# A streaming encoder layer: the sample tile moved to third place, and the transposes of the closing row blocks behind the next output projection

### Which function is being tuned?

```python
def layer(h, p, conv_hist, pool_hist, pos, ...):
    hn = rmsnorm(h, g_mix)
    proj = hn @ w_in                                   # 1024 -> 3072
    hA, bA, cA, zA, vB, zB = jnp.split(proj, [...], axis=-1)
    yA, new_conv = short_conv_mixer(hA, bA, cA, zA, conv_hist, conv_w, conv_b)
    yB, new_pool = pooling_mixer(vB, zB, pool_hist, pos, pool_w, pool_scale)
    h = h + jnp.concatenate([yA, yB], axis=-1) @ w_out # 1024 -> 1024
    gate = jax.nn.sigmoid(rmsnorm(h, g_ple) @ w_ple_gate)
    h = h + (p @ w_ple) * gate
    return h, new_conv, new_pool
# then a final rmsnorm. Prompt: 2 x 16384 new frames; sample: 32 streams x 32 frames with cached history.
```

### What was edited?

The sample tile becomes the third tile (steps 8 to 11), so that the last tile is a prompt tile. Its four row blocks have their output projections in steps 36 to 39, where there are no input projections any more. In the steps from 37 on, TensorE first does the output projection of row block w_at[n], then the transposes of the row block before it, then that one's gate and embedding matmuls; the transposes leave the end of the step before. The PSUM bank list follows the same order, and the SyncE program leaves out input loads that its preamble already has (q up to 9). The other engines' programs keep their order.

```diff
-    SPOS = NPS
+    SPOS = 2
...
             if n == NU:
                 use_bank(("M", n - 1), (v_m, n))
+            if n > NU:
+                if n in w_at:
+                    q = w_at[n]
+                    for hf in range(2):
+                        use_bank(("W", q, hf), (v_add, 2 * q + hf + 1))
+                use_tr(("O", w_at[n - 1]), (v_oT, w_at[n - 1] + 1))
...
-            if n in w_at:
+            if n in w_at and n <= NU:
                 q = w_at[n]
...
-            if n in w_at:
+            if n in w_at and n < NU:
                 use_tr(("O", w_at[n]), (v_oT, w_at[n] + 1))
...
                 if n == NU:
                     pool_mm(n - 1)
+                if n > NU:
+                    if n in w_at:
+                        wout(w_at[n])
+                    o_transposes(w_at[n - 1])
                 if n in g_at:
                     gate(g_at[n])
                     ple(g_at[n])
...
-                if n in w_at:
+                if n in w_at and n <= NU:
                     wout(w_at[n])
...
-                if n in w_at:
+                if n in w_at and n < NU:
                     o_transposes(w_at[n])
...
                     for q in norm_at.get(n + 1, []):
-                        load_xn(q)
+                        if q > 9:
+                            load_xn(q)
```

### What does the profiler show before the change?

One profiled execution on the slowest core, in us unless ns is written; L12 is line 12 of the kernel. 1 busy time (PEld: TensorE's weight loads), 2 busy tenths in 40 slices (PEclk: granted clock), 3 DMA queues, 4 the chain that ended last, 5 costly groups with the idle time before them and its releaser, 6 DMA issues.

```text
span 746.0 us, 11754 instructions; the slowest of 8 cores (736.1 to 746.0 us)
## 1 busy us (share of the span) xinstructions
PE 658.3 (88%) x3515; PEld 319.0 (43%) x3584; DVE 370.1 (50%) x612; ACT 348.8 (47%) x565; POOL 282.2 (38%) x310
## 2 busy tenths in 40 slices
PE   0288848699999999999999999999999999998873
PEld 0133323244444444444444444444444444454531
DVE  0366753345545555555545555455555554545432
ACT  0532354355555555555555555555555444444432
POOL 0326620442264225522453235422642254225232
PEclk9997988899999999999999999999999999999997
DMA  6479935722123121222132223222311121113201
GB/s 204 155 208 307 320 118 185 282 85 85 54 97 125 62 84 65 112 84 86 63 122 73 85 84 114 84 87 85 113 58 56 58 85 58 58 58 89 67 31 56
DMA packets 32525, 80.26 MB, mean 108 GB/s; under 512 B 12480, under 2 KB 13248, under 8 KB 32464
## 3 DMA queue, kind: packets, MB, share of 16 engines
q1 hardware_dynamic: 32464, 79.51, 31.6%
HBM read 62.02 MB, written 17.48 MB: 107 GB/s over the span
## 4 chain that ended last, share of the span: by engine, by line
PE 79%; DMA 5%; issue 4%; DVE 3%; ACT 3%; SPq 3%; POOL 2%; DVEq 0%; POOLq 0%; ACTq 0%
PE PB L347 41%; PE PB L400 16%; PE PB L388 14%; PE TR L353 4%; PE PB L414 4%; DMA icnt_sb<-icnt 2%; DMA th<-w_in 1%; SPq L981 1%; DMA xo<-xp 1%; POOL xo L869 1%; PE PB L375 1%; DVE winb L745 1%; DMA xo<-w_out 1%; ACT th L498 1%; SPq L952 0%
## 5 line engine op out<-in xcount | busy, mean ns | idle before, releaser
L347 PE MATMUL PB<-hnT,winb 128*128 128x512 bf16 (+1 forms) x1718 | 370.8, 369 | 9.2 <-DVE hnT L638 8.1
L347 PEld LDWEIGHTS PB<-hnT,winb 128*128 128x128 bf16 x1728 | 163.0, 100 | 191.6 <-issue 25.1
L818 POOL TENSOR_TENSOR st<-st,nh 128x1 f32<-128x1 f32 x99 | 54.3, 549 | 259.6 <-DVE st L620 136.6
L400 PE MATMUL PB<-wgb,hbT 128*128 128x512 bf16 x496 | 117.5, 389 | 8.6 <-DVE hbT L645 6.3
L388 PE MATMUL PB<-woutb,yT 128*128 128x512 bf16 x501 | 117.9, 379 | 2.2 <-DVE yT L738 0.8
L869 POOL TENSOR_TENSOR xo<-xo,th 128x1024 f32<-128x1024 f32 x33 | 77.7, 2354 | 55.1 <-DVE th L659 50.0
L652 DVE TENSOR_TENSOR xo<-PB,xo 128x512 f32<-128x512 f32 x66 | 45.6, 692 | 69.2 <-PE PB L388 68.4
L400 PEld LDWEIGHTS PB<-wgb,hbT 128*128 128x128 bf16 x528 | 51.3, 100 | 65.6 <-issue 13.0
L388 PEld LDWEIGHTS PB<-woutb,yT 128*128 128x128 bf16 x528 | 51.4, 98 | 62.4 <-issue 1.2
L505 ACT ACTIVATE th<-PB,st 128x512 f32<-128x512 f32 x66 | 45.4, 687 | 65.2 <-PE PB L400 60.4
L681 DVE TENSOR_TENSOR UP<-PB,UP 128x512 f32<-128x512 f32 x32 | 22.2, 692 | 91.7 <-PE PB L347 91.7
(11 more groups left out here) (81 smaller groups left out, 597.6 us busy)
## 6 DMA issues: line engine op xcount, KB each, us to landing
xn<-xp SPq DMA_DIRECT2D x32, 512.0 KB, 5.2
xo<-xp SPq DMA_DIRECT2D x32, 512.0 KB, 3.8
yp<-xo SPq DMA_DIRECT2D x32, 512.0 KB, 2.6
xo<-w_in SPq DMA_DIRECT2D x12, 512.0 KB, 8.8
yT<-w_in SPq DMA_DIRECT2D x8, 512.0 KB, 6.7
pin<-ppT SPq DMA_DIRECT2D x8, 512.0 KB, 4.9
xo<-w_out SPq DMA_DIRECT2D x5, 512.0 KB, 5.3
xo<-w_gate SPq DMA_DIRECT2D x5, 512.0 KB, 7.7
```

The costliest lines, as they stand in the source:

```text
L347: mm = e.matmul(dst[:, 0:n], lhsT=winb[:, k, ch * 128:(ch + 1) * 128], rhs=src[:, k, 0:n], start=(k == 0), stop=(k == 7))
L400: mm = e.matmul(b[:, :], lhsT=hbT[:, k, :], rhs=wgb[:, k, hf * 512:(hf + 1) * 512], start=(k == 0), stop=(k == 7))
L818: e.tensor_tensor(out=col, in0=col, in1=nh[:, :], op=ALU.pow).then_inc(done, 1)
```

### What were the times without the change?

| | |
|---|---|
| time, median of 3 runs (lowest to highest) | 750.18 us (749.25 to 750.26) |
| the profiled execution's own time | 747.57 us |
| its span on the slowest core (all 8: 736.1 to 746.0) | 746.0 us |
| TensorE matmuls busy | 658.3 us, 88% of the span |
| VectorE, ScalarE, GpSimd busy | 370.1, 348.8, 282.2 us |
| share of the chain that ended last: TensorE, DMA, VectorE, ScalarE | 79%, 5%, 3%, 3% |

### What happened to the run time?

The edit cost 2.2% of the run time.

With the sample tile third and the transposes moved behind the next output projection, the kernel takes 766.18 us (median of 4 runs, 765.46 to 766.73) against 749.71 us before (median of 4, one run more than in the table above): a ratio of 1.0222, 95% interval 1.0204 to 1.0240, or 16.5 us more. The profiled execution itself took 765.91 us, with a span of 764.4 us on the slowest core (core 5), against 747.57 and 746.0 us before. Some executions fall into a slower state, in which the cores of one die show a lower granted clock; the times here are those of the others.

The account below looks back on a forecast made before the run. TensorE has hardly a gap from about 160 us to step 32, so its waits elsewhere count: 15 more at the end, 0 to 4 in early steps, up to 2 back, taken as +15: 765 us, range 758 to 771.

Parts of the forecast that it names:

- new cost at the end: End, from step 36: four row blocks without input projections cost 20 us where one cost 5, so 15 more.
- the short steps: Sample's four short steps, moved to third place: TensorE's 7.6 us idle stays or grows by up to 4.
- the start: Step 4 loses one norm ahead of the cast; its 6.7 us wait for hb may shorten by about 2.
- The price per row block: Closing row blocks: first pays 1.7 us for the copy, two about 5 each, last about 8.5 without output projection.
- The chain and its length: After each gate: tanh, gated add (2.35 us), square, cast release the next transposes; 1.92 us waiting, copy 1.67 more.
- 16.7 us of waiting: Kernel before, from step 36 on: TensorE idle for 32.5 - 15.8 = 16.7 us.
- The clock: Closing row blocks: 1.3 of about 5 us is clock; first matmuls after waits took 0.45 us, about twice full-clock time.

### Why was the prediction right?

The forecast was 765 us, as 15 us of new cost at the end, 0 to 4 in the short steps and up to 2 back at the start (at the middles of the two small ranges that is 16, not the 15 it used); 766.18 us was measured, 16.5 more than before.

**Main cause: with a prompt tile last, four row blocks instead of one run their output part without input projections around them, and in that stretch ScalarE and VectorE, which run in program order, both put a row block's cast and copy behind the gated add and squares of the row block before.** TensorE waits, its clock falls, and the end costs 16.7 us beyond the work that moved there: 10.8 of it are pauses, most of the rest slower matmuls. Moving the add, the cast and the copy of the closing row blocks ahead on the two engines, with nothing else changed, took the kernel from 766.18 to 751.75 us. Moving the add and the cast alone, which leaves VectorE's copy behind the final norm, gave 765.96 us: 8.9 us of waiting for the cast went, and the waits for the copy grew from 5.9 to 16.7 us. The Trainium skill, page "TensorE: Matmul & The Clock Gate", section "Architectural detail: the array is 16× 32×32, not 1× 128×128", says that ScalarE's and VectorE's queues are strict FIFO; both runs agree with it. With both moved, the kernel is still 4.0 us above the 747.78 us of the kernel before in the same session; what these are made of was not tested.

**The price per row block.** The forecast gave 1.7 us to the first closing row block, 5 each to the next two and 8.5 to the last, 20 in all, against 5 for the one block before. Measured on core 5: 1.2 us for the first; then waits of 1.77 for the cast and 1.63 for the copy with a gate 2.95 us too long, waits of 1.77 and 1.64 with a gate 1.69 too long, waits of 5.35 and 1.43 with a gate 1.92 too long; with transposes that were 0.3 to 0.5 us slower that is about 22. The chain and its length were right. The reading that ScalarE's cast alone releases the next block was half of it: VectorE held it as well, which the timeline of before doesn't show, since a wait names only the engine that came last. The forecast also read 16.7 us of waiting into the end of the kernel before; 10.2 of them lie behind TensorE's last matmul, which ended at 735.8 of 746.0 us. Its sum didn't use that figure.

**The clock.** The forecast added 1.3 us of slow matmuls to each closing row block but the first. It was 1.7 to 2.9, and it went with the waits: when the cast and the copy were moved ahead, a closing row block had one wait of 1.1 to 2.4 us in place of two of 1.4 to 5.4, and all gates took 3.61 us.

**The short steps.** 0 to 4 us more was forecast, because the next tile's norms now share these steps. On core 5 they grew by 3.1 us: 1.8 are the transposes of norms that lie in these steps now, and TensorE's waits in them rose from 6.5 to 7.6 us. Third or fifth place makes no difference: with the sample fifth the kernel took 766.73 us.

**The missed term.** The three steps behind the sample have no gate to cover VectorE's pooled tile, and TensorE waits 1.20 us in each. The forecast did not have these 3.6 us. Putting the pooling matmul one projection later in these three steps gave 763.25 us, and took 3.6 us out of the stretch before step 36 on every core.

**The start.** Up to 2 us back was forecast. The one wait for the cast in step 4 went from a median of 6.0 us over the cores to 5.0, but the first embedding matmul comes at 145.0 us before and 145.2 now in the median, with cores up to 8 us apart, so a gain at the start is not shown.

**How near the number came.** On core 5 the sum closes: its first embedding matmul comes 2.0 us sooner, the stretch to step 36 is 18.8 us shorter (24.6 of work moved out, 5.8 of waits and moved transposes in), the end is 41.3 us longer, so 20.6 more with what rounding leaves, as its spans say (743.8 and 764.4 us). The forecast had 15 of this; the 3.6 us of the missed term and 1.7 more at the end are most of what it lacked. The time goes by the slowest core, which was core 0 before with 746.0 us, hence the smaller 18.4 us between the spans; and the profiled execution of before was 2.1 us faster than the median of its kernel, hence 16.5 between the medians. So the mechanism was forecast, but that 765 lies so near to 766.18 us is partly luck.

**The new order of the transposes.** Putting them back at the end of their own step, with the sample third, gave 769.66 us. The second half of the change is worth 1.3 us by the traces and 3.5 by the times, not an output projection per row block: the transposes wait for the cast, and the cast's release doesn't depend on where TensorE's program puts them. What the first closing row block gains, the last one, with no projection left, pays back.

### What carries over to other kernels?

Before moving a short tile from the end of a pipeline, count how many blocks then run their tail without cover, and follow one block's chain through every engine that runs in order: each of them must let the next block's short releasing instruction pass the previous block's long one, or mending one queue only hands the wait to the next. Reordering the engine that waits does little when the release comes from elsewhere. Where a step loses its filler work, look for the wait that the filler had covered.

### What did the runs show of the hardware?

The clock followed the pauses at the end. In the changed kernel, after a closing pause of 1.77 us, 0.9 us of transposes and another 1.63 us of waiting, the granted clock over the next gate was 0.53, and that gate's matmuls of 512 columns started 0.43 us apart (718.68, 719.11, 719.53 in the weight loads), the lower of the two levels, 1.2 GHz. With cast and copy moved ahead, TensorE paused 1.1 to 2.4 us per row block and the granted clock stayed at 1.00, with 3.61 us per gate by the profile and 3.45 between its first matmul and the next operation's, or 0.216 us a matmul at 2.4 GHz. So about 9 us of removed pauses brought 6.6 us of faster gates with them. The length of the last pause alone does not tell the clock: in the kernel before, the gate behind a pause of 2.19 us took 4.95 us, and with cast and copy moved ahead the gate behind one of 2.36 us took 3.61. The Trainium skill, page "TensorE: Matmul & The Clock Gate", section "Wait — 56ns, not 53.3ns?", gives 426.7 ns and 215.7 ns between starts at the two levels for 512 columns; the traces here agree with both.
